# Keys of the latent attention in column groups: the rotary part of four tiles in one bank, the other part of two heads in one bank

### Which function is being tuned?

```python
MLA_HEADS = 4; MLA_NOPE_DIM = 64; MLA_ROPE_DIM = 32; MLA_V_DIM = 128
MLA_Q_RANK = 384; MLA_KV_RANK = 256
...
proj = h @ w_in
dq, dk, dv, cq, ckv, kr = jnp.split(proj, IN_SPLITS, axis=-1)
...
cq = rmsnorm(cq, mla_q_norm)
q = (cq @ mla_w_uq).reshape(B, S, MLA_HEADS, MLA_QK_DIM)
q_nope, q_rope = jnp.split(q, [MLA_NOPE_DIM], axis=-1)
q_rope = apply_rope(q_rope, cos_r, sin_r)
ckv = rmsnorm(ckv, mla_kv_norm)
kv = (ckv @ mla_w_ukv).reshape(B, S, MLA_HEADS, MLA_NOPE_DIM + MLA_V_DIM)
k_nope, mv = jnp.split(kv, [MLA_NOPE_DIM], axis=-1)
kr = apply_rope(kr, cos_r, sin_r)                       # (B, S, ROPE) shared by heads
kr = jnp.broadcast_to(kr[:, :, None, :], (B, S, MLA_HEADS, MLA_ROPE_DIM))
qm = jnp.concatenate([q_nope, q_rope], axis=-1)[:, :, :, None, :]
km = jnp.concatenate([k_nope, kr], axis=-1)[:, :, :, None, :]
om = causal_block_attention(qm, km, mv, MLA_QK_DIM ** -0.5, lambda p: p[:, :, 0])
```

### Which lines change?

The rotary part of the keys is projected once for all four tiles: 32 matmuls with 32 output rows each, tile t4 into partitions 32·t4 to 32·t4+31 of one bank, in an order in which the four tiles take turns at each k. Before, there were 8 matmuls for each tile, 96 rows wide, of which 32 rows were used. One rotation (`rope_keys`) then serves the four tiles where four did; it writes the same eight pieces of `QK`. The keys' other part of two heads goes into the two halves of one bank with one `yield`, where there were two banks and two yields. The tables of the latent group are loaded during the second differential attention, and twelve more pieces of table are read for the quarters. The yields of lane M get fewer: one of `W_PROJ` (0.85) in the place of four for each sequence, and one of `W_UP` (0.65) in the place of two for each pair of heads and tile. `rmla` gets its 32-row pattern on all 128 rows.

```diff
--- before.py
+++ after.py
@@ -743,6 +743,27 @@
                     I("dve", "tensor_tensor", r=[t1R, t2R], w=[dstR], out=dst[rows, :], in0=t1[rows, :], in1=t2[rows, :], op=ALU.add)
             defer(partB)
 
+        def rope_keys(pb):
+
+            qb, qbR = btM.next()
+            I("act", "activation", r=[PR[pb]], w=[qbR], out=qb[:], in_=PS[pb], func=AF.Identity)
+
+            def partB():
+                pr = psM.take()
+                I("pe", "matmul", r=[qbR, cmR], w=[PR[pr]], out=PS[pr], lhsT=rmla, rhs=qb[:], start=True, stop=True)
+                t1, t1R = ftM.next()
+                I("dve", "tensor_tensor", r=[PR[pb], tabR[2]], w=[t1R], out=t1[:], in0=TAB[:, 1024:1536], in1=PS[pb], op=ALU.mult)
+                psM.give(pb)
+                t2, t2R = ftM.next()
+                I("dve", "tensor_tensor", r=[PR[pr], tabR[6]], w=[t2R], out=t2[:], in0=TAB[:, 3072:3584], in1=PS[pr], op=ALU.mult)
+                psM.give(pr)
+                for q in range(4):
+                    rows = slice(32 * q, 32 * q + 32)
+                    for c in range(2):
+                        dst, dstR = gran(QK, qkR, 8 + c * 4 + q)
+                        I("dve", "tensor_tensor", r=[t1R, t2R], w=[dstR], out=dst[r96, :], in0=t1[rows, :], in1=t2[rows, :], op=ALU.add)
+            defer(partB)
+
         def tables(s, tt):
             posi = accsb[:].rearrange("p a b -> p (a b)")[:, 0:512].bitcast(I32)
             S.dma("sp", w=[accsbR], stream="pos", out=posi, in_=pos[s:s + 1, tt * 512:(tt + 1) * 512].broadcast_to([128, 512]))
@@ -770,8 +791,11 @@
                 parts = [(slice(32 * r, 32 * r + 32), si, 64 * (1 - si), 32) for r in range(4) for si in range(2)]
             else:
                 parts = [(slice(64 + 16 * r, 80 + 16 * r), si, 32 + 64 * (1 - si), 16) for r in range(2) for si in range(2)]
-            dma_group(tabR, tabDR[s], "tab", [(TAB[rows, si * 2048:(si + 1) * 2048].rearrange("p (t n) -> p t n", t=4),
-                                               tabD[s, :, d0:d0 + n, :].rearrange("t p n -> p t n")) for rows, si, d0, n in parts])
+            moves = [(TAB[rows, si * 2048:(si + 1) * 2048].rearrange("p (t n) -> p t n", t=4), tabD[s, :, d0:d0 + n, :].rearrange("t p n -> p t n")) for rows, si, d0, n in parts]
+            if not diff:
+                moves += [(TAB[32 * q + 16 * r:32 * q + 16 * r + 16, si * 2048 + 1024:si * 2048 + 1536], tabD[s, q, 32 + 64 * (1 - si):48 + 64 * (1 - si), :])
+                          for q in (0, 1, 3) for r in range(2) for si in range(2)]
+            dma_group(tabR, tabDR[s], "tab", moves)
 
         evq = collections.deque()
 
@@ -1027,15 +1051,22 @@
                     wm.release((s, nm, a))
                 extra = [functools.partial(ada_unit, j, wm, WM, WMR) for j in range(24 + 4 * a, 28 + 4 * a)] if s == 0 else []
                 yield from attention([[(c, slice(0, 64)), (c, slice(64, 128))] for c in range(2)], 0.125, lambda g, qc, a=a: evac_diff(2 * a + g, qc),
-                                     [lambda: None] * 24 + extra)
-            load_tab(s, False)
+                                     ([lambda: None] * 8 + [lambda: load_tab(s, False)] if a else []) + [lambda: None] * 20 + extra)
+            bA, bB, bC = wm.get((s, "la")), wm.get((s, "lb")), wm.get((s, "lc"))
+            la = WM[bA][:].rearrange("p (k n) -> p k n", k=8)
+            lb = WM[bB][:].rearrange("p (k n) -> p k n", k=8)
+            lc = WM[bC][:, 0:1280].rearrange("p (k n) -> p k n", k=8)
+            pk = psM.take()
+            for k in range(NK):
+                for t4 in range(4):
+                    I("pe", "matmul", r=[WMR[bC], MUv[t4][k][1]], w=[PR[pk]], out=PS[pk][32 * t4:32 * t4 + 32, :], lhsT=lc[:, k, 128:160], rhs=MUv[t4][k][0],
+                      start=(k == 0), stop=(k == NK - 1), skip_group_check=True)
+            rope_keys(pk)
+            tick(1)
+            yield W_PROJ
             late = None
             for tt in range(4):
                 U = MUv[tt]
-                bA, bB, bC = wm.get((s, "la")), wm.get((s, "lb")), wm.get((s, "lc"))
-                la = WM[bA][:].rearrange("p (k n) -> p k n", k=8)
-                lb = WM[bB][:].rearrange("p (k n) -> p k n", k=8)
-                lc = WM[bC][:, 0:1280].rearrange("p (k n) -> p k n", k=8)
 
                 def lat(wv, b, c0, n):
                     pb = psM.take()
@@ -1043,14 +1074,10 @@
                         I("pe", "matmul", r=[WMR[b], U[k][1]], w=[PR[pb]], out=PS[pb][0:n, :], lhsT=wv[:, k, c0:c0 + n], rhs=U[k][0],
                           start=(k == 0), stop=(k == NK - 1))
                     return pb
-                pk = lat(lc, bC, 64, 96)
-                rope(pk, r96, rmla, [gran(QK, qkR, 8 + c * 4 + tt) for c in range(2)], tt)
+                sk, sc3 = [], []
+                kv2 = [lat(lb, bB, 128, 128)]
                 if late is not None:
                     late()
-                tick(1)
-                yield W_PROJ
-                sk, sc3 = [], []
-                kv2 = [lat(lb, bB, 128, 128)]
                 flush()
                 sk.append(square(PS[kv2[0]], [PR[kv2[0]]], sqM))
                 tick(1)
@@ -1118,15 +1145,18 @@
                         rope(pq, r96, rmla, [qd], tt)
                         tick(1)
                         yield W_UP
-                        pkk = psM.take()
-                        for j in range(2):
-                            I("pe", "matmul", r=[WMR[bkv], U[3 + j][1]], w=[PR[pkk]], out=PS[pkk][0:64, :], lhsT=wukv[:, j, hq * 192:hq * 192 + 64], rhs=U[3 + j][0],
-                              start=(j == 0), stop=(j == 1))
+                    pkk = psM.take()
+                    for j in range(2):
+                        for c in range(2):
+                            hq = 2 * a + c
+                            I("pe", "matmul", r=[WMR[bkv], U[3 + j][1]], w=[PR[pkk]], out=PS[pkk][64 * c:64 * c + 64, :], lhsT=wukv[:, j, hq * 192:hq * 192 + 64],
+                              rhs=U[3 + j][0], start=(j == 0), stop=(j == 1), skip_group_check=True)
+                    for c in range(2):
                         kd = gran(QK, qkR, 8 + c * 4 + tt)
-                        I("act", "activation", r=[PR[pkk]], w=[kd[1]], out=kd[0][0:64, :], in_=PS[pkk][0:64, :], func=AF.Identity)
-                        psM.give(pkk)
-                        tick(1)
-                        yield W_UP
+                        I("act", "activation", r=[PR[pkk]], w=[kd[1]], out=kd[0][0:64, :], in_=PS[pkk][64 * c:64 * c + 64, :], func=AF.Identity)
+                    psM.give(pkk)
+                    tick(1)
+                    yield W_UP
                     flush()
                     for _ in vproj([wukv4[:, j, 2 * a:2 * a + 2, 64:192] for j in range(2)], U[3:5], WMR[bkv], tt, True):
                         tick(1)
@@ -1456,8 +1486,8 @@
         else:
             rdiff[j - 32, j] = 1.0
     rmla = np.zeros((128, 128), np.float32)
-    for j in range(64, 96):
-        if (j - 64) < 16:
+    for j in range(128):
+        if j % 32 < 16:
             rmla[j + 16, j] = -1.0
         else:
             rmla[j - 16, j] = 1.0
```

### What does the profiler show before the change?

One profiled execution on the slowest core, in us unless ns is written; L12 is line 12 of the kernel. 1 busy time (PEld: TensorE's weight loads), 2 busy tenths in 40 slices (PEclk: granted clock), 3 DMA queues, 4 the chain that ended last, 5 costly groups with the idle time before them and its releaser, 6 DMA issues.

```text
span 3061.1 us, 42691 instructions; the slowest of 8 cores (3041.2 to 3061.1 us)
## 1 busy us (share of the span) xinstructions
PE 2843.8 (93%) x16528; PEld 1355.0 (44%) x16528; DVE 1402.7 (46%) x2808; ACT 1255.3 (41%) x1751; POOL 75.1 (2%) x147
## 2 busy tenths in 40 slices
PE   3999988999899999999978999999999999999998
PEld 1344433444454444544434445544454444444443
DVE  2555215445465445344445545654535444532532
ACT  2421105335434456454235453555755624322311
POOL 1000000000000000000000000000000000000000
PEclk9999999999999999999989999999999999999999
DMA  9678985476924934552793334334245368436446
GB/s 212 116 146 160 201 217 170 125 213 129 205 81 111 180 124 99 121 155 104 234 281 117 97 104 125 111 116 144 75 135 154 119 234 281 138 110 200 165 121 223
DMA packets 144138, 470.76 MB, mean 154 GB/s; under 512 B 17376, under 2 KB 21216, under 8 KB 129760
## 3 DMA queue, kind: packets, MB, share of 16 engines
q1 hardware_dynamic: 127600, 399.80, 41.2%
q0 software_dynamic: 16336, 68.23, 15.0%
HBM read 452.83 MB, written 100.66 MB: 181 GB/s over the span
## 4 chain that ended last, share of the span: by engine, by line
PE 75%; DMA 12%; ACT 5%; DVE 5%; SPq 1%; issue 1%; POOL 0%; ACTq 0%; DVEq 0%; POOLq 0%
PE psall L127 75%; ACT pt L127 3%; DMA hst<-xL 2%; DMA h<-hst 2%; DMA h<-qk 2%; DMA wf<-sdn 2%; SPq L127 1%; DMA wf<-wgu 1%; DMA wf<-w_ada 1%; ACT mu L127 1%; DMA qk<-h 1%; ACT L127 1%; DVE accsb L127 1%; DVE qk L127 1%; DVE mu L127 1%
## 5 line engine op out<-in xcount | busy, mean ns | idle before, releaser
L127 PE MATMUL psall<-uf,wf 128*128 128x512 bf16 x4224 | 1036.7, 384 | 39.7 <-DMA wf<-wgu 13.2
L127 ACT ACTIVATE pt<-psall 128x1024 bf16<-128x1024 f32 (+3 forms) x520 | 452.8, 872 | 458.4 <-PE psall L127 456.9
L127 PEld LDWEIGHTS psall<-uf,wf 128*128 128x128 bf16 x4224 | 399.9, 99 | 472.2 <-issue 36.7
L127 PE MATMUL psall<-actf,wf 128*128 128x512 bf16 x2112 | 514.4, 385 | 16.6 <-DMA wf<-sdn 16.6
L127 ACT ACTIVATE ftf<-psall 128x512 f32<-128x512 f32 x352 | 210.0, 597 | 658.3 <-PE psall L127 638.4
L127 DVE SCALAR_TENSOR_TENSOR ftf<-ftf,psall 128x512 f32<-128x512 f32 x352 | 241.1, 685 | 443.6 <-ACT ftf L127 412.5
L127 PE MATMUL psall<-mu,wm 128*128 128x512 bf16 (+2 forms) x1312 | 328.9, 381 | 13.7 <-ACT mu L127 9.6
L127 PE MATMUL psall<-mixb,wf 128*128 128x512 bf16 x1408 | 323.0, 384 | 9.0 <-ACT mixb L127 6.7
L127 PEld LDWEIGHTS psall<-actf,wf 128*128 128x128 bf16 x2112 | 200.0, 99 | 226.0 <-issue 18.7
L127 DVE SCALAR_TENSOR_TENSOR hst<-psall,SC,hst 128x512 f32<-128x512 f32 x120 | 90.0, 750 | 434.5 <-PE psall L127 260.4
L127 DVE TENSOR_TENSOR actf<-ftf,psall 128x512 bf16<-128x512 f32 x264 | 180.9, 685 | 195.2 <-PE psall L127 192.8
(11 more groups left out here) (113 smaller groups left out, 1993.6 us busy)
## 6 DMA issues: line engine op xcount, KB each, us to landing
wf<-sgu SPq DMA_DIRECT2D x242, 512.0 KB, 4.1
wf<-sdn SPq DMA_DIRECT2D x192, 352.0 KB, 4.2
h<-hst SPq DMA_DIRECT2D x120, 256.0 KB, 4.5
xt<-h SPq DMA_DIRECT2D x30, 1024.0 KB, 7.2
wm<-w_ada POOLq DMA_DIRECT2D x32, 512.0 KB, 11.0
hst<-xL SPq DMA_DIRECT2D x64, 256.0 KB, 7.4
qk<-h SPq DMA_DIRECT2D x16, 1024.0 KB, 6.6
h<-qk SPq DMA_DIRECT2D x16, 1024.0 KB, 9.6
```

The lines of the kernel that those rows point to most:

```text
L127: ins = getattr(eng, o.fn[0])(**o.fn[1])
```

### How fast was the old version?

| | before |
|---|---|
| time, median of 3 (lowest to highest) | 3066.21 us (3059.49 to 3182.67) |
| the profiled execution: its time, its span | 3062.68 us, 3061.1 us |
| spans of the eight cores | 3041.2 to 3061.1 us |
| TensorE (PE) matmul busy | 2843.8 us, 93% of the span |
| PE weight load busy (beside the matmuls) | 1355.0 us, 44% |
| VectorE (DVE) busy | 1402.7 us, 46% |
| ScalarE (ACT) busy | 1255.3 us, 41% |
| chain of waits that ended last: PE, DMA, ACT, DVE | 75%, 12%, 5%, 5% |

### Faster or slower?

The edit hardly moved the run time (-0.36%).

The changed kernel took 3053.34 us (median of 11 runs). The kernel before had 3085.57 us over all its 11 runs and 3066.21 over its first three. Those medians hold runs in which the cores of a die were granted a lower clock, so every comparison here is made over the other runs. Their ratio is 0.9964, with a 95% interval of 0.9951 to 0.9976: about 11 us faster (7 to 15).

A forecast was written before the change was run, and what follows sets the result against it. The prediction took TensorE to bound the kernel where the change acts: savings of 14 to 17 us, less stalls of 1 to 2 us for each sequence, left about 12 us off some 3063, so 3051 us, range 3039 to 3066.

The forecast's parts named there:

- the one from work to time: First latent projections: TensorE is busy 23.50 of 23.50 us, so matmul time taken out comes off the end almost whole.
- burst on VectorE: Key rotation: two products and eight sums back to back, 6.5 us, stall lane F 1 to 2 us for each sequence.
- four column groups at once: Keys' rotary projection: four matmuls overlap, 6.9 us becomes 1.8 to 3.5, saving 7 to 10 us in all.
- The term for the halves: Keys' other part: 16 groups of four matmuls, 0.86 us each before and some 0.53 after, saving 5 us.
- the loss at a switch: TensorE, from the score matmuls: each change of layout between matmuls loses 0.10 us.
- The earlier table load saves little: Latent group's tables, loaded earlier: little saved, since TensorE was not idle there; no size given.

### Where the prediction was right, and where it failed

The forecast was 3051 us: 12 us less than some 3063. The measured ratio of 0.9964 (0.9951 to 0.9976) makes 11 us less. The direction and the main cause were right. The step that failed is the one from work to time. The prediction took 14 to 17 us of matmul time out, let it come off the end almost whole because TensorE is busy there, and held back only 2 to 4 us for a burst on VectorE. The runs showed 19.9 us less TensorE work, of which 12.9 reached the spans, because TensorE now waited 7.9 us where it had waited 1.0, for a copy that the prediction did not mention; the burst cost nothing. The work was counted too small and the loss too small, by similar amounts. That the sum came out near 12 us is luck.

**The cause: four column groups at once.** In the projections TensorE was busy without a gap, and its work got shorter. The 32 matmuls that write quarters of a bank took 1.84 us for a sequence, where four tiles had taken 4 x 1.73 = 6.9 us, so 10 us for both. The prediction said 1.8 to 3.5 us. What shows that this overlap brings the gain: with the same instructions made full width, one after another (6.92 us for the 32, and 0.86 in place of 0.56 us for the keys' other part), and nothing else altered, the kernel took 1.0023 of the time before (1.0005 to 1.0041) in place of 0.9964.

**The term for the halves was too small.** The prediction took 0.86 us for two heads' four matmuls before, 0.53 after, 5 us in all. Before, they were two separate pairs, and a pair cost 0.55 us, not 2 x 0.216 = 0.43: each paid 0.12 us for entering and leaving the narrow layout. After, four cost 0.56. The saving is 16 x 0.54 = 9 us. The Trainium skill ("TensorEngine Tiling (Array Packing)", Key Properties) says that a change of tiling mode drains the engine; these 0.12 us agree with it. The prediction knew the loss at a switch and charged it only to the changed kernel.

**A term was missing: the wait that the missing work made.** The prediction went from "TensorE is busy for 23.50 of 23.50 us here" to "time taken out comes off the end almost whole". The row is of the projections; the halves act later, at the queries. There a head's key matmuls and their `yield` (the point where other work is let in) had also been the time in which ScalarE copied the first query's rotary rows for the rotation's matmul. Without them, TensorE waited 7.9 us in nine places for that copy, where it had waited 1.0 us once. With the halves alone, the four key rotations left as they were, the wait was 8.6 us. With the weights of the query yields raised by half and all else of the change kept, it was 2.4 us and the kernel took 0.9940 (0.9913 to 0.9967) of the time before. TensorE's idle time grew by 7.1 us from the kernel before to the changed one and fell by 7.8 us again with those weights. What the wait costs in time is thus bounded, not shown to the us: the intervals of 0.9940 and 0.9964 overlap, and with the halves alone the profiled execution had other waits shorter by almost as much.

**The burst on VectorE did not cost 1 to 2 us in each sequence.** The eight sums ran as one block of 5.24 us, and TensorE was busy for 23.00 of 23.00 us around them (slowest core, second sequence; it did not wait beside them in the first either). The projections that come next read nothing that the sums write.

**"The earlier table load saves little" was read from the wrong kernel.** TensorE was not idle there before, because one rotation served one tile, and the load had only four pieces. In the changed kernel the load has 16, and the one rotation waits for all of them. With the load put back behind the attention, they took 8.35 us to issue, VectorE waited 9.21 us for them, TensorE stopped for 1.88 and 3.23 us, and the ratio was 0.9992 (0.9978 to 1.0005) in place of 0.9964. In the kernel before no engine waited for these tables, so moving the load there should save nothing (this was not run); in the changed kernel most of the gain is lost without the move.

What stays open: the keys in quarters alone removed 11.8 us of TensorE work and 8.7 us of mean span; where the other 3 us went is not traced beyond 1.4 us more idle time, and one profiled execution of each kernel is too few to find 2 us.

### What carries over to other kernels?

Narrow matmuls that write other columns of the array, placed next to each other, cost almost nothing beyond the first (here four in 0.23 us, one in 0.216): look for 32- and 64-wide outputs and bring them together into one bank. When a piece of work is taken out between a copy and the matmul that reads it, put other work in its place, and look at the waits of that matmul, not only at the engine's busy time. When several small steps are merged into one, their inputs are all wanted at the time of the first: move the loads with them.

### What did the runs show of the hardware?

Four column groups overlapped fully: 0.23 us for a round of four 512-column matmuls, against 0.216 us for one.

With the 32 matmuls ordered so that eight in a row used the same quarter, they took 4.47 us: four single starts, twelve pairs, four single starts, 0.216 us a step. The Trainium skill ("TensorE: Matmul & The Clock Gate", The mechanism) says that matmuls start and end strictly in order. By that rule overlap is possible only where one quarter's eight meet the next, it could save 3 x 0.216 us of 6.9, and some 6.3 us would be left; the measured 4.47 us decides. The pairs fit a quarter's last four beside the next quarter's first four, 3 x 4 x 0.216 = 2.6 us saved by that count, and 2.4 measured with the switch of layout in it. Why four, no run here shows.

In the kernel with the table load put back, TensorE (PE) stood still for 3.23 us up to 2123.92. After that the granted clock was 0.54 over the next stretch, so mostly at the lower of its two levels (1.2 and 2.4 GHz). The windows view of that kernel, core 3:

```profile
2120.00:2125.00 5.00, 1.77 (x7) 0.53 (x5) 4.89 (x10) 3.62 (x4) 0.00 (x0) 0.78 0.00 0
2125.00:2130.00 5.00, 5.00 (x14) 1.77 (x13) 3.68 (x11) 1.32 (x2) 0.00 (x0) 0.54 0.00 0
2130.00:2135.00 5.00, 5.00 (x25) 2.29 (x24) 1.57 (x6) 1.19 (x2) 0.00 (x0) 1.00 0.00 0
```

A stall of 3 us therefore cost 5, since the 12 matmuls behind it took 4.77 us in place of 2.6: PE is busy for 5.00 of 5.00 us in the second line, but with 14 matmuls where the next has 25.
